# The branch gates' projection of a hybrid layer by Strassen's scheme (7 quarter products for 8), with the first expert weights loaded late

## The chip, the cores and the metric

One core of a Trainium2 chip runs the whole layer as one program. The metric is the device time of one execution in microseconds; the median of three executions of the kernel before is 576.35 us. Everything is float32.

## What is computed

One layer for 256 tokens of width 1024, cut to what matters here:

```python
h = rmsnorm(x, norm_g)                          # 256 x 1024
aq, ak, av, ao, ai, af, bq, bk, bv, cq, ck, cv, gates = split(h @ w_in)   # gates: 3 x 1024 columns
ha, hb, hc = mlstm(...), band_attention(...), diff_attention(...)         # 256 x 512 each
g = sigmoid(gates).reshape(S, 3, 1024)
y = g[:, 0] * (ha @ w_br[0]) + g[:, 1] * (hb @ w_br[1]) + g[:, 2] * (hc @ w_br[2])
x = x + y @ w_o
x = x + hier_moe(rmsnorm(x, norm2_g))           # 32 experts, 3 MB of weights each, 2 per token
```

The change concerns `gates`: h (256 x 1024) times 3072 columns of w_in.

## The kernel before

**Memory.** Everything lives in a few large SBUF tensors. `stream` holds two slots of 4096 floats per partition for weight blocks of 2 MB (1024 rows x 512 columns); `early`, `expert0`, `gates`, `mid`, `cst` hold activations first and expert weights later. `ring` is a list of 20 places of 1 MB each ("chunks") in these tensors, through which all 96 expert weight matrices pass; the first three places of it are the three thirds of `expert0`.

**Projection in slots.** The tensor engine (PE) walks a list of 33 pieces: 4 conv, 2+2+2+2 value, 1 small, 8 norm pieces, and last 12 gate pieces (numbers 21 to 32). A gate piece makes 256 columns of `gates`, transposed, as one PSUM bank of 128 x 512: two halves of 128 columns each, and for each 8 matmuls (k = 0 to 7) with a 128x128 block of weights as the stationary operand and hT (128 rows of h transposed, all 256 tokens) as the moving one (L1617). The two banks `piece_ps` take turns. A float32 matmul shows in the trace as two weight loads and two matmul instructions, so a gate piece is 32 instructions, while the program's order lists it as 16. Units of attention (4 of A, 4 of C, 8 of B) run inside the same slots: unit u has its scores in slot 12+u, its probabilities turned one slot later, its values two slots later. So slots 21 to 29 hold gate pieces and steps of attention units on PE, 30 to 32 gate pieces alone.

```python
for i in range(NP + DRAIN + 1):
    unit_steps(i)                                # scores of unit i-12, turn of i-13, values of i-14 ...
    ...
    ins = pe.matmul(ps[:, SEQ*half:SEQ*half+SEQ], w[:, k, P*ch:P*ch+P], hT[:, k, :], start=(k == 0), stop=(k == KD-1))
```

**The other engines in a gate slot.** The scalar engine (ACT) copies the bank into `gates` (L948), for the first 7 gate pieces as a plain copy whose sigmoid is taken later, in slot 28, after a table switch (L854). The vector engine (DVE) adds biases and takes row maxima of the scores (L1075), waits for ACT's exponentials (L903) and scales them (L1126 to L1131). GpSimd (POOL) has nothing to do in gate slots.

**After the gates** come 12 branch pieces (L1640, three weight blocks of 4 pieces each, order A, C, B; DVE multiplies each by its gate at L1251, POOL adds at L793), then the output projection (L1697, two weight blocks), routing, and the expert stage (L491 to L619), in which the two engines work on pairs of experts.

**Transfers.** One queue, that of the sync engine (SP), issues nearly all of them in program order. Weight block n of the projection waits until the block that held its slot (n-2) has been used (L692). Chunks 0 to 2 are issued after block 3; chunks 3 to 5 after the last branch block and one half of the output weights (L703); the other half of the output weights is issued when the second branch block has been used; chunks 6 and 7 follow, then 8 to 14 once the last branch piece has been multiplied, 15 to 19 at later points, and from then on a chunk is issued whenever the chunk that held its place has been used.

Of the kernel before, what the change touches and what calls it, by code (L numbers as in the profile page):

```python
# [25 lines left out]
ALU = mybir.AluOpType  # L26
# [5 lines left out]
P = 128  # L32
# [114 lines left out]
def build_hybrid_layer(nc, x, norm1_g, w_in, a_conv_w, a_conv_b, a_gate_bias, a_out_norm_g,  # L147
# [4 lines left out]
    with ctx:  # L152
# [3 lines left out]
        def sem(name):  # L156
            return ctx.enter_context(nc.semaphore(name))
# [40 lines left out]
        slots_w = [stream[:, n * 4096:(n + 1) * 4096] for n in range(2)]  # L198
# [38 lines left out]
        ring = (places(expert0, 0, 3) + places(early, 0, 3) + places(early, 5 * CHUNK_FLOATS, 1)  # L237
# [59 lines left out]
        block_in = [sem("block_in0"), sem("block_in1")]  # L297
# [10 lines left out]
        csig_ready, conv_ready = sem("csig_ready"), sem("conv_ready")  # L308
        gate_ready, outgate_ready = sem("gate_ready"), sem("outgate_ready")
# [64 lines left out]

        def block_sb(n, k):

            mem = slots_w[n % 2] if n < n_in + 4 else early[:, EXPERT_FLOATS:EXPERT_FLOATS + 4096]
            return mem.rearrange("p (k n) -> p k n", k=k)
# [4 lines left out]
        late_gates = [i for i in gate_pieces if i < SIG_SLOT]  # L383
# [12 lines left out]
        def gate_of(g):  # L396

            return gates[:, 2 * SEQ * g:2 * SEQ * (g + 1)]

# [277 lines left out]
        with nc.Block() as block:  # L677
            @block.sync
            def _(sp):
                for t in range(TT):  # L680
                    sp.dma_start(xs[:, t, :], x[0, P * t:P * t + P, :]).then_inc(x_in[t], 16)
                for n, key in enumerate(blocks[:-1]):
                    if n >= 2:
                        sp.wait_ge(piece_done, last_piece[n - 2] + 1)
                    src_ap, k = block_source(key)
                    if n == 0:

                        sp.dma_start(block_sb(n, k)[:, :, 0:SEQ], src_ap[:, :, 0:SEQ]).then_inc(half_in, 16)
                        sp.dma_start(block_sb(n, k)[:, :, SEQ:], src_ap[:, :, SEQ:]).then_inc(block_in[n % 2], 16)
                        load_rest(sp)  # L690
                        continue
                    sp.dma_start(block_sb(n, k), src_ap).then_inc(block_in[n % 2], 16)  # L692
                    if n == 1:
                        load_tables(sp)
                    if n == 3:
                        for j in range(3):
                            load_chunk(sp, j)
                    if n == n_in + 2:
# [6 lines left out]
                        for j in range(3, 6):  # L705
                            load_chunk(sp, j)
# [47 lines left out]
            def _(pool):  # L754
                pool.memset(warm, 0.0).then_inc(warm_ready, 1)
                pool.memset(w_if[:, :, :], 0.0).then_inc(w_if_zero, 1)
                for i in range(NP + 1):
# [15 lines left out]
                    if i >= 1 and i - 1 < NP and PIECES[i - 1][1] == "ao":  # L773
# [3 lines left out]
                        pool.tensor_tensor(out_gate[:, g, :], out_gate[:, g, :], ga, ALU.mult).then_inc(outgate_ready, 1)  # L777
                    if i == IG + 1:
# [21 lines left out]
            def _(act):  # L800
# [32 lines left out]
                for i in range(NP + DRAIN + 1):  # L833
# [14 lines left out]
                    if i == SIG_SLOT:  # L848

                        act.preload_act_table_set(SIGMOID_SET)  # L850
                        for p in late_gates:
                            n = PIECES[p][2]
                            act.wait_ge(bank_free[p % 2], freed(p))
# [74 lines left out]
                    if i < NP:  # L928
                        kind, name, n = PIECES[i]
                        ps = piece_ps[i % 2]  # L930
                        act.wait_ge(piece_done, i + 1)
# [852 lines left out]
```

## Time and profile before

| what | value |
|---|---|
| three executions | 575.68, 576.35, 578.49 us |
| the profiled execution | 576.26 us, of which 574.2 us are the span from its first to its last instruction |
| granted PE clock over the span | 0.999 |
| gate pieces, first start to last end | 179.2 to 271.6 us |
| branch pieces | 271.6 to 313.1 us |
| output projection, its inserted routing steps included | 313.1 to 346.0 us |
| expert stage | 351 to 570 us |

All times are read from the span's start. A line number such as L1617 is that of the kernel before. "Busy" of PE counts pipelined matmuls whose ends are modelled, so two instructions in a row overlap in the records; the distance between starts (the pitch) tells the rate, and the chain of waits gives it as duration over count.

### The profile page before, as it was taken

Reading aid. Unit: us, or ns where it says so; the run is one execution under the profiler, and the core shown is the slowest. Engines: PE = TensorE matmul, PEld = TensorE weight load, DVE = VectorE, ACT = ScalarE, POOL = GpSimd, SP = SyncE. Lnnn points to the kernel's source line nnn. Section 1 sums busy time; section 2 is a strip of 40 time slices with the busy share of each in tenths; the row PEclk is TensorE's granted clock in tenths of the full one; section 3 lists DMA queues with packets and bytes.
Section 4 is the critical chain, followed back from the end, with each engine's and each line's share of the span. In section 5 each row is a group of like instructions: output and inputs, shape, how many; then the busy total and the mean of one; then the engine's idle time right before and its main releaser. Section 6 shows DMA issues by size and latency. Waiting matters only on the chain.

```text
span 574.2 us, 8495 instructions
## 1 busy us (share of the span) xinstructions
PE 562.3 (98%) x3384; PEld 368.3 (64%) x3384; DVE 139.3 (24%) x518; ACT 121.9 (21%) x312; POOL 39.4 (7%) x42
## 2 busy tenths in 40 slices
PE   8999999999999999999999999999999999999985
PEld 5874588678857888888887467644555555444451
DVE  3440202234432221000111135233111112122212
ACT  3101212335553222501000114211111111111111
POOL 0013501100110000000033000000000000000000
PEclk9999999999999999999999999999999999999999
DMA  9959334442144322343499926799999999999982
GB/s 266 312 189 385 128 124 147 146 147 79 69 148 146 131 85 95 131 146 148 153 391 406 421 92 250 272 422 420 420 420 420 420 420 421 420 420 422 420 372 76
DMA packets 41462, 150.72 MB, mean 263 GB/s; under 512 B 6300, under 2 KB 8908, under 8 KB 29004
## 3 DMA queue, kind: packets, MB, share of 16 engines
q1 hardware_dynamic: 40640, 149.51, 66.8%
q8 instruction: 29, 0.48, 0.3%
q10 hardware_dynamic: 780, 0.62, 0.3%
q14 instruction: 13, 0.11, 0.1%
HBM read 149.07 MB, written 1.05 MB: 261 GB/s over the span
## 4 chain that ended last, share of the span: by engine, by line
PE 91%; DMA 5%; DVE 1%; ACT 1%; SPq 0%; issue 0%; DVEq 0%
PE piece L1617 29%; PE piece L1602 10%; PE sum_ps L537 7%; PE score L537 7%; PE piece L1640 7%; PE piece L1697 5%; DMA gates<-in_w_e_up_dram 5%; PE score L590 4%; PE piece L608 4%; PE outT_ps L590 4%; PE score L1487 2%; PE sum_ps L491 1%; PE sum_ps L1568 1%; PE turn_ps L1504 1%; PE score L491 1%; DMA xs<-in_x_dram 1%
## 5 line engine op out<-in xcount | busy, mean ns | idle before, releaser
L1617 PE MATMUL piece<-mid,stream 128*128 128x256 f32 x768 | 170.5, 380 | 0.7 <-DVE mid L1027 0.5
L1617 PEld LDWEIGHTS piece<-mid,stream 128*128 128x128 f32 x768 | 144.5, 190 | 23.3 <-issue 4.2
L1602 PE MATMUL piece<-stream,mid 128*128 128x512 f32 x128 | 56.9, 594 | 0.7 <-ACT stream L940 0.7
L1602 PEld LDWEIGHTS piece<-stream,mid 128*128 128x128 f32 x128 | 23.8, 190 | 28.8 <-issue 27.2
L1640 PE MATMUL piece<-mid,stream 128*128 128x256 f32 x192 | 41.6, 379 | 0.0
L1640 PEld LDWEIGHTS piece<-mid,stream 128*128 128x128 f32 x192 | 36.5, 190 | 5.0
L608 PE MATMUL piece<-work 64*128 64x512 f32 x52 | 25.7, 615 | 0.3 <-ACT work L599 0.3
L537 PE MATMUL score<-early,work 128*64 128x256 f32 x144 | 25.2, 381 | 0.5 <-DMA early<-in_w_e_up_dram 0.5
L599 ACT COPY work<-score 128x512 f32<-128x512 f32 x16 | 9.4, 586 | 61.9 <-PE score L590 54.5
L537 PE MATMUL sum_ps<-mid,work 128*64 128x256 f32 x128 | 21.6, 381 | 0.3 <-DMA mid<-in_w_e_gate_dram 0.3
L537 PE MATMUL sum_ps<-early,work 128*64 128x256 f32 x112 | 21.7, 381 | 0.0
L948 ACT ACTIVATE gates<-piece 128x512 f32<-128x512 f32 x12 | 7.2, 597 | 64.2 <-PE piece L1617 64.2
L526 DVE COPY work<-stream 128x256 f32 x56 | 12.7, 288 | 31.5 <-issue 31.4
L793 POOL TENSOR_TENSOR mid<-mid,work 128x512 f32<-128x512 f32 x8 | 10.1, 1264 | 136.8 <-DVE work L1251 136.8
L537 PEld LDWEIGHTS score<-early,work 128*64 128x64 f32 x144 | 15.6, 137 | 5.7 <-issue 1.7
L903 ACT ACTIVATE work<-work,st 128x128 f32<-128x128 f32 (+1 forms) x40 | 17.4, 449 | 2.2 <-DVE st L1091 2.2
L567 DVE COPY work<-score 128x256 f32<-128x256 f32 x8 | 3.4, 425 | 59.5 <-PE score L560 59.5
L567 DVE COPY work<-sum_ps 128x256 f32<-128x256 f32 x8 | 3.4, 425 | 58.0 <-PE sum_ps L560 58.0
L537 PEld LDWEIGHTS sum_ps<-early,work 128*64 128x64 f32 x112 | 13.0, 137 | 6.7 <-issue 2.5
L537 PEld LDWEIGHTS sum_ps<-mid,work 128*64 128x64 f32 x128 | 13.5, 137 | 5.1 <-issue 2.1
L764 POOL TENSOR_TENSOR early<-work,mid 128x512 f32<-128x512 f32 x8 | 10.3, 1287 | 92.0 <-ACT mid L917 92.0
L1251 DVE TENSOR_TENSOR mid<-piece,gates 128x512 f32<-128x512 f32 x4 | 2.8, 691 | 52.1 <-PE piece L1640 52.1
(323 smaller groups left out, 807.8 us busy)
## 6 DMA issues: line engine op xcount, KB each, us to landing
stream<-in_w_in_dram SPq DMA_DIRECT2D x15, 2048.0 KB, 7.8
early<-in_w_e_up_dram SPq DMA_DIRECT2D x11, 1024.0 KB, 19.6
early<-in_w_e_gate_dram SPq DMA_DIRECT2D x9, 1024.0 KB, 22.3
mid<-in_w_e_gate_dram SPq DMA_DIRECT2D x9, 1024.0 KB, 14.6
early<-in_w_e_down_dram SPq DMA_DIRECT2D x9, 1024.0 KB, 27.1
stream<-in_w_e_down_dram SPq DMA_DIRECT2D x8, 1024.0 KB, 23.0
expert<-in_w_e_gate_dram SPq DMA_DIRECT2D x7, 1024.0 KB, 15.0
gates<-in_w_e_up_dram SPq DMA_DIRECT2D x7, 1024.0 KB, 16.1
```

Source lines behind the costliest of these rows:

```text
L491: ins = pe.matmul(up[TWIN * e:TWIN * e + TWIN, D_EXPERT * part:D_EXPERT * (part + 1)], (xw, xw_second)[t][e // 2][:, k, TWIN * (e % 2):TWI ...
L526: dve.tensor_copy(xw[i][:, :, TWIN * t:TWIN * t + TWIN], xg[:, :, bass.ds(offs[i][t], TWIN)]).then_inc(S["xw_ready"], 1)
L537: ins = pe.matmul(up[WIN * i:WIN * i + WIN, D_EXPERT * part:D_EXPERT * (part + 1)], xw[i][:, k, :], turned_in(places_in[i])[:, k, :], star ...
L590: ins = pe.matmul(down_ps[half][out_at:out_at + TWIN, :], hidT[:, in_at:in_at + TWIN], rows_in(down_in[i])[:, f, 512 * half:512 * half + 5 ...
L608: ins = pe.matmul(acc_ps[t][half][:, :], selT[rows, :], ysb[rows, 512 * half:512 * half + 512], start=first(m), stop=False)
L764: pool.tensor_tensor(qk[:, at:at + 2, :].rearrange("p n t -> p (n t)"), ug[n % 2], rs_w[n % 2], ALU.mult).then_inc(qk_ready, 1)
L903: last = act.activation(ap, ap, ACT.Exp, bias=nm[z][:, col:col + 1], **kw)
L1487: ins = pe.matmul(ps[:, at:at + seen], q[:, tokens:tokens + 128], k[:, 0:seen], start=True, stop=True)
L1602: ins = pe.matmul(ps[:, :], hT[:, k, P * n:P * n + P], w[:, k, :], start=(k == 0), stop=(k == KD - 1))
L1617: ins = pe.matmul(ps[:, SEQ * half:SEQ * half + SEQ], w[:, k, P * ch:P * ch + P], hT[:, k, :], start=(k == 0), stop=(k == KD - 1))
L1640: ins = pe.matmul(piece_ps[i % 2][:, SEQ * half:SEQ * half + SEQ], w[:, k, P * ch:P * ch + P], branchT[:, BRANCH_ORDER[j // 4], k, :], sta ...
L1697: ins = pe.matmul(piece_ps[i % 2][:, :], yT[:, k, P * t:P * t + P], w[:, k, :], start=(k == 0), stop=(k == KD - 1))
```

## The change

A gate piece W (1024 x 256) times h (1024 x 256 tokens) is cut in quarters: W in two halves of rows (k 0 to 3, 4 to 7) and of columns, h in two halves of rows and of tokens. Seven products of quarters (Winograd's form of Strassen's scheme) replace eight. Each product is 4 matmuls with 128 moving columns. For them

- h needs four sums of quarters, made once by DVE in slot 9 (`h_sums`, in the memory where yT will be),
- each gate piece needs four sums of weight quarters, a slot ahead: POOL makes s1 and, in place in the weight block, s3; DVE makes s2 and s4 (`weight_sums`),
- three products go to the bank `sum_ps`, which ACT copies to `work` (`shared_of`); four go to the piece's own bank; DVE adds all together in four operations (`sum_products`), with one small sum by POOL (`shared_pair`),
- every sigmoid is taken in place from the sums: for pieces 21 to 26 in slot 28, for the later ones a slot after their own.

Weight blocks of the gates and branches use a third slot, `expert0[:, 0:4096]`, and the sums of weights sit in `early` and `expert0` at 4096. So no expert chunk is loaded at block 3 any more; chunks 0 to 3 are issued when the branch blocks have been issued and the attention is over, 4 and 5 when the first branch block has been used. The ring has the same 20 places with the first six in another order.

```diff
-        slots_w = [stream[:, n * 4096:(n + 1) * 4096] for n in range(2)]
+        slots_w = [stream[:, 0:4096], stream[:, 4096:8192], expert0[:, 0:4096]]
+        quarters = [mem[:, 4096:4096 + 3 * 512].rearrange("p (j k n) -> p j k n", j=3, n=P) for mem in (early, expert0)]
+        h_sums = mid[:, 6144:8192].rearrange("p (j k n) -> p j k n", j=4, n=P)
...
-        ring = (places(expert0, 0, 3) + places(early, 0, 3) + places(early, 5 * CHUNK_FLOATS, 1)
+        ring = (places(early, 0, 3) + places(expert0, 2 * CHUNK_FLOATS, 1) + places(expert0, 0, 2) + places(early, 5 * CHUNK_FLOATS, 1)
...
+        home = [n % 2 for n in range(first_gates)] + [2, 0, 1, 2, 0, 1] + [2, 1, 0, 1]
...
+        def quarter(i, cols, ks):
+
+            at = SEQ * (PIECES[i][2] % 2) + P * cols
+            return block_sb(piece_block[i], KD)[:, 4 * ks:4 * ks + 4, at:at + P]
...
-                    if n >= 2:
-                        sp.wait_ge(piece_done, last_piece[n - 2] + 1)
+                    if same_home(n) is not None:
+                        sp.wait_ge(piece_done, last_piece[same_home(n)] + 1)
...
-                    if n == 3:
-                        for j in range(3):
-                            load_chunk(sp, j)
                     if n == n_in + 2:
...
                         sp.wait_ge(hx_ready, len(normed))
-                        for j in range(3, 6):
+                        for j in range(4):
+                            load_chunk(sp, j)
+                        sp.wait_ge(piece_done, last_piece[n_in] + 1)
+                        for j in range(4, 6):
                             load_chunk(sp, j)
...
+                    if i + 1 in gate_pieces:
+                        g, b = gate_pieces.index(i + 1), piece_block[i + 1]
+                        s1 = quarters[g % 2][:, 0]
+                        pool.wait_ge(block_in[home[b]], 16 * turn_of(b))
+                        pool.wait_ge(piece_done, i)
+                        pool.tensor_tensor(s1, quarter(i + 1, 1, 0), quarter(i + 1, 1, 1), ALU.add).then_inc(w_sums_p, 1)
+                        pool.wait_ge(w_sums_p, 2 * g + 1)
+                        pool.tensor_tensor(quarter(i + 1, 1, 0), quarter(i + 1, 0, 0), quarter(i + 1, 1, 0), ALU.subtract).then_inc(w_sums_p, 1)
+                    if i in gate_pieces:
+                        g = gate_pieces.index(i)
+                        pool.wait_ge(shared_read, g + 1)
+                        pool.tensor_tensor(shared_pair(g), shared_of(g)[:, P:2 * P], shared_of(g)[:, 2 * P:3 * P], ALU.add).then_inc(shared_sum, 1)
...
                         elif kind == "gate":
-                            if n == 0:
-                                act.wait_ge(bias_ready, 12)
-                            func = ACT.Copy if i in late_gates else ACT.Sigmoid
-                            act.activation(gate_of(n), ps[:, :], func).then_inc(bank_free[i % 2], 1)
+                            act.wait_ge(shared_done, n + 1)
+                            if n >= 2:
+                                act.wait_ge(z_ready, n - 1)
+                            act.copy(shared_of(n), sum_ps[:, 0:384]).then_inc(shared_read, 1)
+                    if i >= SIG_SLOT and i - 1 < NP:
+                        n = PIECES[i - 1][2]
+                        act.wait_ge(z_ready, n + 1)
+                        act.activation(gate_of(n), gate_of(n), ACT.Sigmoid).then_inc(gate_ready, 1)
...
+                def weight_sums(i):
...
+                    dve.tensor_tensor(s2, s1, quarter(i, 0, 0), ALU.subtract).then_inc(w_sums_v, 1)
+                    dve.wait_ge(w_sums_v, 2 * g + 1)
+                    dve.tensor_tensor(s4, quarter(i, 0, 1), s2, ALU.subtract).then_inc(w_sums_v, 1)
+
+                def sum_products(i):
...
+                    dve.tensor_tensor(both, ps[:, 3 * P:4 * P], got[:, 0:P], ALU.add).then_inc(z_step, 1)
+                    dve.tensor_tensor(z[:, 0:3 * P], ps[:, 0:3 * P], got, ALU.add).then_inc(bank_free[i % 2], 1)
+                    dve.wait_ge(shared_sum, n + 1)
+                    dve.wait_ge(z_step, 2 * n + 1)
+                    dve.tensor_tensor(z[:, 3 * P:4 * P], shared_pair(n), both, ALU.add).then_inc(z_step, 1)
+                    dve.wait_ge(bank_free[i % 2], freed(i))
+                    dve.tensor_tensor(z[:, P:3 * P].rearrange("p (j n) -> p j n", j=2), z[:, P:3 * P].rearrange("p (j n) -> p j n", j=2),
+                                      both.unsqueeze(1).to_broadcast([P, 2, P]), ALU.add).then_inc(z_ready, 1)
...
+                    if i - 1 in gate_pieces:
+                        sum_products(i - 1)
+                    if i + 1 in gate_pieces:
+                        weight_sums(i + 1)
+                    if i == IG + 3:
...
+                        dve.tensor_tensor(h_sums[:, 0], hT[:, 0:4, P:], hT[:, 0:4, 0:P], ALU.subtract).then_inc(h_sums_ready, 1)
...
+                        elif kind == "gate":
+                            s1, s2, s4 = (quarters[n % 2][:, j] for j in range(3))
...
+                                for k in range(4):
+                                    ins = pe.matmul(out, w_part[:, k, :], h_part[:, k, :], start=start and k == 0, stop=stop and k == 3)
...
+                            else:
+                                pe.wait_ge(shared_read, n)
+                            product(sum_ps[:, 0:P], quarter(i, 0, 0), h[0][0], True, True)
+                            pe.wait_ge(w_sums_p, 2 * n + 2)
+                            product(sum_ps[:, P:2 * P], s1, h_sums[:, 0], True, True)
+                            product(sum_ps[:, 2 * P:3 * P], quarter(i, 1, 0), h_sums[:, 2], True, True).then_inc(shared_done, 1)
+                            product(ps[:, 0:P], quarter(i, 0, 1), h[1][0], True, True)
+                            product(ps[:, 2 * P:3 * P], quarter(i, 1, 1), h_sums[:, 3], True, True)
+                            pe.wait_ge(w_sums_v, 2 * n + 2)
+                            product(ps[:, 3 * P:4 * P], s2, h_sums[:, 1], True, True)
+                            ins = product(ps[:, P:2 * P], s4, h[1][1], True, True)
```

**On PE**, the end of slot 23 and slot 24 ( `score`, `turn_ps` and `value_ps` rows are steps of attention units). Before:

```order
L1617 MATMUL piece<-mid,stream 128x256 x16
L1487 MATMUL score<-early 128x128 x2
L1487 MATMUL score<-early 128x256 x2
L1504 MATMUL turn_ps<-cst,work 128x128 x3
L1617 MATMUL piece<-mid,stream 128x256 x16
```

And now:

```order
L1692 MATMUL piece<-mid,early 128x128 x8
L1571 MATMUL score<-early 128x128 x2
L1571 MATMUL score<-early 128x256 x2
L1588 MATMUL turn_ps<-cst,work 128x128 x3
L1692 MATMUL sum_ps<-mid,stream 128x128 x4
L1692 MATMUL sum_ps<-mid,expert 128x128 x4
L1692 MATMUL sum_ps<-mid,stream 128x128 x4
L1692 MATMUL piece<-mid,stream 128x128 x8
L1692 MATMUL piece<-mid,expert 128x128 x8
```

Sixteen matmuls of 256 moving columns have become 28 of 128, each still with a 128x128 block of weights to load; the attention steps stand where they stood.

**On SP**, from the last projection blocks to the chunks behind the output weights. Before:

```order
L443 DMA expert<-in_w_e_gate_dram 128x2048 x3
L692 DMA stream<-in_w_in_dram 128x8x512 [waits piece_done] x12
L692 DMA stream<-in_w_branch_dram 128x4x1024 [waits piece_done] x3
L703 DMA early<-in_w_out_dram 128x8x512 [waits sc_read,pv_done]
L443 DMA early<-in_w_e_gate_dram 128x2048 [waits hx_ready]
L443 DMA early<-in_w_e_up_dram 128x2048 x2
L692 DMA stream<-in_w_out_dram 128x8x512 [waits piece_done]
```

And now:

```order
L721 DMA stream<-in_w_in_dram 128x8x512 [waits piece_done] x2
L721 DMA expert<-in_w_branch_dram 128x4x1024 [waits piece_done]
L721 DMA stream<-in_w_branch_dram 128x4x1024 [waits piece_done] x2
L729 DMA early<-in_w_out_dram 128x8x512 [waits sc_read,pv_done]
L472 DMA early<-in_w_e_gate_dram 128x2048 [waits hx_ready]
L472 DMA early<-in_w_e_gate_dram 128x2048 x2
L472 DMA expert<-in_w_e_gate_dram 128x2048
L472 DMA expert<-in_w_e_up_dram 128x2048 [waits piece_done]
L472 DMA expert<-in_w_e_up_dram 128x2048
L721 DMA stream<-in_w_out_dram 128x8x512 [waits piece_done]
```

Three chunks have moved from the first projection blocks to the place between the branch blocks and the second half of the output weights. The last branch block now waits for a slot that gate pieces used, no longer for the first branch block.

**On DVE**, one slot of a B unit that holds a gate piece. Before:

```order
L1075 ISA work,st<-score,early 128x128 [waits tp_done,sc_done]
L1075 ISA st 128x1
L1075 ISA work,st<-score,early 128x256
L1075 ISA st 128x1
L1085 TENSOR_SCALAR st<-st 128x2 [waits sc_read,v_step]
L1126 RECIPROCAL st<-st 128x2 [waits ex_done]
L1129 TENSOR_SCALAR work<-work,st 128x128 [waits v_step]
L1131 TENSOR_SCALAR work<-work,st 128x256
```

And now, from the last two of these rows on:

```order
L1200 TENSOR_SCALAR work<-work,st 128x128 [waits v_step]
L1202 TENSOR_SCALAR work<-work,st 128x256
L1097 TENSOR_TENSOR mid<-piece,work 128x128 [waits shared_read,piece_done]
L1098 TENSOR_TENSOR gates<-piece,work 128x384
L1101 TENSOR_TENSOR gates<-work,mid 128x128 [waits z_step,shared_sum]
L1103 TENSOR_TENSOR gates<-gates,mid 128x256 [waits bank_free1]
L1086 TENSOR_TENSOR early<-early,stream 128x512 [waits w_sums_p]
L1088 TENSOR_TENSOR early<-stream,early 128x512 [waits w_sums_v]
```

Six operations have been added to the slot: four that put the piece before together and two that make weight sums for the next one.

## Rows read from the trace of the kernel before

**Rows 1.** The page: engines' busy time; transfer rate in 40 slices of 14.4 us.

```profile
PE 562.3 (98%) x3384; PEld 368.3 (64%) x3384; DVE 139.3 (24%) x518; ACT 121.9 (21%) x312; POOL 39.4 (7%) x42
...
GB/s 266 312 189 385 128 124 147 146 147 79 69 148 146 131 85 95 131 146 148 153 391 406 421 92 250 272 422 420 420 420 420 420 420 421 420 420 422 420 372 76
```

**Rows 2.** Chain that ended last, in order of time: start, duration, what.

```profile
236.11 6.91 PE piece L1617 x32
...
243.82 27.82 PE piece L1617 x128
271.64 41.44 PE piece L1640 x192
313.08 14.73 PE piece L1697 x34
```

**Rows 3.** Timeline of PE in slot 14 (L1517, L1518 left out): start, duration, what.

```profile
112.08 0.39 PE L1516 MATMUL value_ps<-early,work 128*128 128x128 f32 x2
...
112.75 1.45 PE L1602 MATMUL piece<-stream,mid 128*128 128x512 f32 x3
```

**Rows 4.** The same chain, where other matmuls with a 128x128 load each stand.

```profile
331.55 1.71 PE sum_ps L1655 x16
...
371.05 0.89 PE turn_ps L1719 x8
371.95 0.89 PE value_ps L1719 x8
```

**Rows 5.** Groups of instructions by line and form: busy us, mean ns, idle before.

```profile
L1251 DVE TENSOR_TENSOR work<-piece,gates 128x512 f32<-128x512 f32 x8 | 5.5, 691 | 22.1 <-PE piece L1640 22.1
L578 DVE TENSOR_TENSOR work<-work 128x128 f32<-128x128 f32 x16 | 4.7, 292 | 2.5 <-PE value_ps L608 2.0
L554 DVE TENSOR_TENSOR work<-sum_ps,work 128x256 f32<-128x256 f32 x8 | 3.4, 424 | 0.3
L793 POOL TENSOR_TENSOR mid<-mid,work 128x512 f32<-128x512 f32 x8 | 10.1, 1264 | 136.8 <-DVE work L1251 136.8
```

**Rows 6.** Windows, piece start to piece start of slots 24 and 25 (columns: us, PE, PEld, DVE, ACT, POOL busy).

```profile
204.16:212.20 8.04, 8.04 (x45) 6.68 (x43) 1.81 (x11) 2.23 (x7) 0.00 (x0) 1.00 0.02 2
212.20:220.64 8.44, 8.44 (x45) 7.00 (x45) 1.16 (x6) 1.96 (x6) 0.00 (x0) 1.00 0.69 248
```

**Rows 7.** Timeline of DVE in slot 24.

```profile
203.72 0.29 DVE L1075 CUSTOM_DVE_ANT_0 work<-score,early 128x128 f32<-128x128 f32 x1 [5.72 <-PE score L1487]
...
205.86 0.17 DVE L1126 RECIPROCAL st<-st 128x2 f32<-128x2 f32 x1 [1.23 <-ACT work L903]
...
206.26 0.35 DVE L1131 TENSOR_SCALAR work<-work,st 128x256 f32<-128x256 f32 x1
```

**Rows 8.** Timeline around 60 us: tiny DVE sums while POOL works.

```profile
56.13 6.58 POOL L783 TENSOR_TENSOR early<-gates,cst 128x256 f32<-128x256 f32 x8
...
59.48 0.81 DVE L1177 TENSOR_TENSOR st<-st 128x8 f32<-128x8 f32 x1
```

**Rows 9.** DMA issues: engine, count, KB each, us from issue to landing (three windows).

```profile
stream<-in_w_branch_dram SPq DMA_DIRECT2D x1, 2048.0 KB, 8.0
...
early<-in_w_e_up_dram SPq DMA_DIRECT2D x2, 1024.0 KB, 15.6
...
stream<-in_w_out_dram SPq DMA_DIRECT2D x1, 2048.0 KB, 13.5
```

**Rows 10.** Timeline of SP's queue: issues around the output weights.

```profile
290.26 1.20 SPq L443 DMA_DIRECT2D early<-in_w_e_up_dram x2
299.30 0.38 SPq L692 DMA_DIRECT2D stream<-in_w_out_dram x1
```

**Rows 11.** Windows of the second branch block (same columns; last: GB/s).

```profile
285.40:299.30 13.90, 13.90 (x66) 12.24 (x65) 2.76 (x4) 0.00 (x0) 3.79 (x3) 1.00 0.94 346
```

**Rows 12.** Chain near its end: start, duration, what.

```profile
524.21 26.44 DMA gates<-in_w_e_up_dram
```

**Rows 13.** What PE waited for: total us, times, longest.

```profile
PE sum_ps L537 <- DMA gates<-in_w_e_up_dram: 1.3, 1, 1.3
```

More of the change, by code:

```diff
@@ L373, in block_source, with turn_of, same_home @@
             return w_in[0].rearrange("(k p) n -> p k n", p=P)[:, :, at:at + 512], KD
+        first_gates = blocks.index(("g", 0))
+        home = [n % 2 for n in range(first_gates)] + [2, 0, 1, 2, 0, 1] + [2, 1, 0, 1]
+        def turn_of(n):
+            return home[:n + 1].count(home[n])
+        def same_home(n):
+            return max((m for m in range(n) if home[m] == home[n]), default=None)
         def block_sb(n, k):
-            mem = slots_w[n % 2] if n < n_in + 4 else early[:, EXPERT_FLOATS:EXPERT_FLOATS + 4096]
+            mem = slots_w[home[n]] if n < n_in + 4 else early[:, EXPERT_FLOATS:EXPERT_FLOATS + 4096]
             return mem.rearrange("p (k n) -> p k n", k=k)
@@ L382, in build_hybrid_layer @@
         gate_pieces = [i for i, p in enumerate(PIECES) if p[0] == "gate"]
-        late_gates = [i for i in gate_pieces if i < SIG_SLOT]
+        late_gates = [i for i in gate_pieces if i < SIG_SLOT - 1]
         IG = [p[0] for p in PIECES].index("igate")
@@ L398, in gate_of, with shared_of, shared_pair @@
             return gates[:, 2 * SEQ * g:2 * SEQ * (g + 1)]
+        def quarter(i, cols, ks):
+            at = SEQ * (PIECES[i][2] % 2) + P * cols
+            return block_sb(piece_block[i], KD)[:, 4 * ks:4 * ks + 4, at:at + P]
+        def shared_of(g):
+            return work[:, 512 * (g % 2):512 * (g % 2) + 384]
+        def shared_pair(g):
+            return work[:, 512 * (g % 2) + 384:512 * (g % 2) + 512]
         def piece_of(name, half):
@@ L930, in _ @@
                         ps = piece_ps[i % 2]
-                        act.wait_ge(piece_done, i + 1)
+                        if kind != "gate":
+                            act.wait_ge(piece_done, i + 1)
                         if kind == "norm":
@@ L1243, in _ @@
                     p = gate_pieces[j]
-                    if p in late_gates:
-                        dve.wait_ge(gate_ready, late_gates.index(p) + 1)
+                    if True:
+                        dve.wait_ge(gate_ready, gate_pieces.index(p) + 1)
                     else:
@@ L1602, in _, with product @@
                                 ins = pe.matmul(ps[:, :], hT[:, k, P * n:P * n + P], w[:, k, :], start=(k == 0), stop=(k == KD - 1))
+                        elif kind == "gate":
+                            s1, s2, s4 = (quarters[n % 2][:, j] for j in range(3))
+                            def product(out, w_part, h_part, start, stop):
+                                for k in range(4):
+                                    ins = pe.matmul(out, w_part[:, k, :], h_part[:, k, :], start=start and k == 0, stop=stop and k == 3)
+                                return ins
+                            h = [[hT[:, 4 * ks:4 * ks + 4, P * t:P * t + P] for t in range(TT)] for ks in range(2)]
+                            if n == 0:
+                                pe.wait_ge(h_sums_ready, 4)
+                                pe.wait_ge(rs_ready, len(norm_pieces))
+                            else:
[9 more added lines that the diff above has]
+                            ins = product(ps[:, P:2 * P], s4, h[1][1], True, True)
                         else:
@@ L1683, in _ @@
                     pe.wait_ge(zg_ready, 11 + j) if j < 2 else pe.wait_ge(x1_ready, j - 1)
-                    pe.wait_ge(*((last_block_in, 16) if half else (block_in[b % 2], 16 * (b // 2 + 1))))
+                    pe.wait_ge(*((last_block_in, 16) if half else (block_in[home[b]], 16 * turn_of(b))))
                     w = block_sb(b, KD)
```

30 lines of the change are left out of this document (24 added, 6 removed).

## The prediction

> **What bounds the kernel now.** I read the page first: PE is busy 562.3 of 574.2 us, the other engines 7 to 24% [rows 1]. The list of PE's waits has one entry above 1 us outside the start, 1.3 us for an expert's weights [rows 13]. So every microsecond taken from PE's instruction stream counts, as long as nothing else takes its place. Then I read the chain that ended last in order of time: from slot 28 on it runs through the gate pieces, the branch pieces and the output projection on PE without a break [rows 2]. The transfer rate tells the other half: it is low while the gates are made, high for three slices from 287 us, then one slice stands at 92 GB/s, and from 373 us to the end it is 420 GB/s in every slice [rows 1]. There the expert stage takes weights about as fast as they come, and near the end the chain even passes through a transfer [rows 12].
>
> **The term that matters: PE's time for a gate piece.** Before, four pieces in a row take 27.82 us for 128 instructions, 0.2173 us each, so a piece of 32 costs 6.955 us [rows 2]. After, a piece is 28 matmuls, 56 instructions, each with its own 128x128 load and 128 moving columns. That shape stands in the trace: six such instructions from 112.08 to 112.75 us, pitch 0.112 us, with satisfied waits ahead of the first [rows 3], and sixteen from 371.05 to 371.95 + 0.89 = 372.84 us, also 0.112 us [rows 4]. I take 0.1118: 56 x 0.1118 = 6.26 us a piece. Twelve pieces: 83.5 - 75.1 = 8.3 us less. The bound below: a piece alone takes 6.91 us for 32 [rows 2], so 128 columns cost 0.108; at that pitch a piece would take 6.05 us and the gain be 10.9 us. The bound above is the last rival.
>
> Why not more or less: sixteen instructions with the same load but only 36 moving columns take 1.71 us, 0.107 each [rows 4]. So the weight load alone already costs 0.107 us, streaming 128 columns costs about 0.108, and the two overlap. The saving is an eighth of the columns less what the load side adds; smaller quarters would gain nothing.
>
> **Waits inside the piece.** PE now waits at up to three places in a piece (for the copy of the last piece's shared products, for POOL's sums, for DVE's sums). If all are long satisfied, there is no price [rows 3]. A border between two pieces with two satisfied waits costs 27.82/4 - 6.91 = 0.045 us [rows 2]. I take one such price a piece, 0.5 us in all. The worst, a whole exposed load of some 0.11 us at all 36 places, is 4 us.
>
> **DVE, POOL and ACT in a gate slot.** DVE is busy 1.2 to 1.8 of some 8.2 us now [rows 6]. Added are six sums. By form: 128 columns 0.292 twice, 256 columns 0.424, 512 columns at most 0.691 twice, 384 columns between 0.424 and 0.691, say 0.56 [rows 5]: 2.95 us, and 4.15 us if all cost 0.691. DVE does not only compute: its loop through a B slot, from the scores to the last scaling with ACT's exponentials between (a wait of 1.23 us), lasts from 203.72 to 206.61, 2.9 us [rows 7]. Together 5.9 us, at most 7.05. A unit slot, now 8.04 and 8.44 us long [rows 6], shrinks by 0.7 to 7.3 and 7.7. So it fits, and the results are wanted late: the weight sums a slot later, the freed bank a slot later. POOL adds two sums of 1.264 us [rows 5] and a small one, below 3 us of an idle slot. ACT copies 384 columns where it copied 512 and takes five more separate sigmoids, all in slots where it has over 5 us free [rows 6]. The sums of h in slot 9 are four DVE operations of at most 0.69 us beside a piece of 6.9 us on PE. All this I cost at nothing; its cover is PE's own piece, and it would cost its excess over the slot if the cover went (the second rival).
>
> **Transfers.** Three chunks less at 40 us: nobody on PE waited there for a transfer, so nothing comes of it. The third slot lets a gate block come earlier; also nothing. The tight place is the output weights. Before, their half was issued at 299.30 us and landed 13.5 us later [rows 9, 10], at 312.8, with PE starting on them at 313.08 [rows 2]: 0.3 us to spare. After, the gates end at 271.64 - 7.8 = 263.8 us, and the second and third branch block, the other half of the output weights, and chunks 0 to 3 are issued at once, chunks 4 and 5 at 277.6: in all 3 x 2.1 + 6 x 1.05 = 12.6 MB ahead of the half in question, which is issued 27.7 us behind the gates, at 291.5. At 420 GB/s [rows 1] that is 30.0 us, plus 2.9 us until a first block lands (8.0 us for 2.1 MB [rows 9], of which 5 at that rate): 296.7. The half itself took 6.9 us behind the last chunk ahead of it (chunks issued at 290.26 and landed 15.6 us later, 305.9 [rows 9, 10]), so it lands at 303.6, and PE wants it at 271.64 - 7.8 + 41.44 = 305.3. It holds, by 1.7 us. At the 346 GB/s of the window before [rows 11] it would land at 310.0: a stall of 4.7 us. I take none; that is the upper bound. The first branch block has its own early slot, the second lands about 272 and is wanted at 277.6. Behind the output weights the chunks 8 to 14 follow as before, into the slice that stands at 92 GB/s, so the late 3.1 MB (7.5 us at 420 GB/s) fit in its 11 idle microseconds, and from the routing on, where chunks are issued by what PE has used, everything is the old picture 7.8 us earlier.
>
> **Sum.** 8.3 - 0.5 = 7.8 us off the profiled execution, 576.26 us with its 574.2 us span; it stands 0.1 us from the median of the runs, so against 576.35: **568.5 us**.
>
> **Rivals.**
> *The output weights come late.* For: the margin of 1.7 us rests on a rate. Against: the three slices of the burst from 287 us run at 391, 406 and 421 GB/s [rows 1], and at 400 it would still be in time. Price up to 4.7 us: 570 to 573. Chance 0.12.
> *DVE becomes the bound (slower).* A sum of 8 elements takes 0.81 us on DVE while POOL works on operations of its own [rows 8]: DVE is held up by POOL. If each of DVE's two weight sums, or the two small SBUF sums, waits out one of POOL's 1.264 us, the loop becomes at most 7.05 + 2.5 = 9.6 us against a slot of 7.5: 2.1 us in each of the seven slots 21 to 27, and without attention 6.7 against 6.3 in five, 16.6 us: 585 us. It starts to cost at a loop of 7.5 us and decides for slower from 9.1 (11 us lost in seven slots). Against it: the expected loop is 5.9, and POOL's sums begin when the slot does, while DVE is at its scores. Chance 0.07.
> *The gain is handed back to the transfers.* If the last 200 us are a race of 420 GB/s and the three late chunks simply lengthen it, 7.5 us return: 576. For: the rates and the chain's end [rows 1, 12]. Against: the idle slice ahead of it. It comes true if that slice's room is gone. Chance 0.08.
> *PE's waits expose loads*: 4 us back, 572. Chance 0.05.
> *Loads don't overlap at this size.* Then an instruction costs 0.107 + 0.108 and the gates 144.5 us in place of 83.5: 637 us. This very shape speaks against it [rows 3, 4]. Chance 0.02.
> A rule in the Trainium skill stands behind that last case: "TensorE: Matmul & The Clock Gate", section "The mechanism", says that a weight load overlaps matmuls in flight only where it goes to other rows of the array; every load here covers all rows, so by it the sum would be the 637 us above. The trace disagrees: its loads of all 128 rows are hidden [rows 3, 4].
> Behind the DVE case stands "SBUF — State Buffer", section "Who interferes with whom": a VectorE instruction with two SBUF inputs and a GpSimd instruction that reads SBUF lock each other out for a whole instruction. Four of the six new sums are of that kind, both of POOL's too; the trace agrees [rows 8], and by it the time would move towards 585.
>
> **How the numbers follow.** Forecast 0.66, with its own range 565.5 to 570. The range given leaves out the slow and the neutral cases: 565.5 (pitch 0.108) to 574 (late weights and exposed loads together) holds about 0.83. No change means within 0.5%, 2.9 us, about what a measurement here can tell. Faster by more, below 573.5: 0.66 + 0.12 + 0.05 = 0.83. Same: 0.09, nearly all the neutral case. Slower: 0.08, DVE, loads.
>
> **What would show it.** Gate pieces of 56 instructions in 6.2 to 6.3 us on PE; four in a row near 25.1 us; gates ending near 263.8; no entry of PE waiting for DVE, ACT or POOL above 0.3 us; the output weights landing ahead of PE's start on them; from there every stage as long as before. Wrong would be: a pitch above 0.12, DVE idle time in gate slots gone, or an expert stage that has grown.

## The result

The changed kernel takes 568.37 us (median of 4, 567.94 to 568.42) against 577.32 us for the kernel before in the same session (4 runs): ratio 0.9845, 95% interval 0.9816 to 0.9875. On a second chip the same pair gave 568.18 against 576.83, ratio 0.9847 (0.9831 to 0.9864). The profiled execution is 568.35 us with a span of 566.6, against 576.26 and 574.2: 7.9 us less, where 7.8 were forecast. The medians lie 9.0 us apart in the first session and 8.7 on the second chip, because the medians of the kernel before there, 577.32 and 576.83, are higher than the 576.35 that the forecast started from. The 7.9 us are those of the two traces, and it is these that the account below explains.

The page of the changed kernel, to be compared with [rows 1], gives the engines' busy time and the transfer rate by slices of 14.2 us:

```profile
PE 554.5 (98%) x3672; PEld 371.2 (66%) x3672; DVE 186.3 (33%) x594; ACT 123.7 (22%) x317; POOL 78.1 (14%) x78
...
GB/s 268 301 188 162 137 145 149 149 149 18 280 149 120 119 120 121 149 120 95 407 416 381 403 8 300 315 419 421 420 419 422 419 421 420 419 420 420 420 357 78
```

There are 288 more PE instructions and less PE time. DVE has 47 us more work, POOL 39. The burst of transfers ahead of the expert stage begins a slice earlier (slice 20 of 40 had 153 GB/s, now 407), and the quiet slice behind it is quieter (92 before, now 8).

The chain that ended last (start, duration, what), where [rows 2] stood before:

```profile
179.39 2.68 PE sum_ps L1692 x24
...
238.73 2.88 PE sum_ps L1692 x24
241.61 3.57 PE piece L1692 x32
245.18 2.68 PE sum_ps L1692 x24
247.86 3.57 PE piece L1692 x32
...
260.37 3.57 PE piece L1692 x32
263.94 41.44 PE piece L1747 x192
305.38 14.59 PE piece L1805 x34
```

A gate piece is 24 instructions into the shared bank and 32 into its own. From 245.18 to 263.94 are three pieces, 6.25 us each, 0.1117 us per instruction. The gate stage lasts from 179.39 to 263.94, 84.55 us. Before, it began here and ended at 271.64 [rows 2]:

```profile
179.23 6.91 PE piece L1617 x32
```

That was 92.41 us, so it is 7.86 less. From its end to the end of the span it is 302.7 us now and 302.6 before: nothing is given back. PE's waits (total us, times, longest) have no new entry in the gate slots; the three longest are those of the kernel before, in other line numbers:

```profile
PE outT_ps L1537 <- POOL work L784: 1.3, 1, 1.3
PE sum_ps L566 <- DMA gates<-in_w_e_up_dram: 1.3, 1, 1.3
PE piece L1686 <- ACT stream L982: 0.7, 1, 0.7
```

The next rows are the windows of slots 24 and 25 (us, busy time of PE, PEld, DVE, ACT, POOL) and of one slot with no attention. Weight loading (PEld) is busy 6.91 of 7.39 us in slot 24, against 6.68 of 8.04 in [rows 6], and all of the time in the slot with no attention:

```profile
202.35:209.74 7.39, 7.39 (x69) 6.91 (x67) 6.05 (x17) 2.22 (x7) 2.81 (x4) 1.00 0.02 3
209.74:217.52 7.78, 7.78 (x69) 7.33 (x70) 4.10 (x13) 1.84 (x6) 3.66 (x4) 1.00 0.77 270
...
251.43:257.69 6.26, 6.26 (x59) 6.26 (x58) 4.37 (x6) 1.01 (x2) 3.43 (x3) 1.00 0.00 0
```

### The profile page after: what moved, and what is told of

It is laid out like the page before. It is cut to its first block, busy times and chain, and to the rows that moved or that the text cites. A ratio compares the mean times of both kernels' runs of the same rounds, so it can differ in the third digit from the quotient of the medians.

```text
span 566.6 us, 9234 instructions
## 1 busy us (share of the span) xinstructions
PE 554.5 (98%) x3672; PEld 371.2 (66%) x3672; DVE 186.3 (33%) x594; ACT 123.7 (22%) x317; POOL 78.1 (14%) x78
## 4 chain that ended last, share of the span: by engine, by line
PE 91%; DMA 6%; DVE 1%; ACT 1%; SPq 0%; issue 0%; DVEq 0%
PE piece L1724 15%; PE piece L1686 10%; PE piece L1692 8%; PE sum_ps L566 8%; PE score L566 7%; PE piece L1747 7%; PE sum_ps L1692 6%; PE piece L1805 5%; DMA gates<-in_w_e_up_dram 5%; PE score L619 4%; PE piece L637 4%; PE outT_ps L619 4%; PE score L1571 2%; PE sum_ps L520 1%; PE sum_ps L1652 1%; PE turn_ps L1588 1%
## 5 line engine op out<-in xcount | busy, mean ns | idle before, releaser
L1724 PE MATMUL piece<-mid,stream 128*128 128x256 f32 x384 | 85.7, 380 | 0.7 <-DVE mid L1073 0.5
L1724 PEld LDWEIGHTS piece<-mid,stream 128*128 128x128 f32 x384 | 72.2, 190 | 13.2 <-issue 3.6
L1747 PE MATMUL piece<-mid,stream 128*128 128x256 f32 x128 | 27.8, 379 | 0.0
L1747 PEld LDWEIGHTS piece<-mid,stream 128*128 128x128 f32 x128 | 24.3, 190 | 3.3
L566 PE MATMUL score<-early,work 128*64 128x256 f32 x112 | 21.7, 381 | 0.0
L1692 PE MATMUL piece<-mid,expert 128*128 128x128 f32 x160 | 19.2, 275 | 0.0
L1692 PEld LDWEIGHTS piece<-mid,expert 128*128 128x128 f32 x160 | 18.5, 192 | 0.0
L566 PEld LDWEIGHTS score<-early,work 128*64 128x64 f32 x112 | 13.0, 137 | 7.8 <-issue 2.5
L1277 DVE TENSOR_SCALAR work<-piece,par 128x512 f32<-128x512 f32 x8 | 6.0, 752 | 35.9 <-ACT work L978 35.9
L1692 PE MATMUL sum_ps<-mid,stream 128*128 128x128 f32 x128 | 17.2, 277 | 0.0
## 6 DMA issues: line engine op xcount, KB each, us to landing
gates<-in_w_e_up_dram SPq DMA_DIRECT2D x7, 1024.0 KB, 15.9
```

The source lines that it names most:

```text
L566: ins = pe.matmul(up[WIN * i:WIN * i + WIN, D_EXPERT * part:D_EXPERT * (part + 1)], xw[i][:, k, :], turned_in(places_in[i])[:, k, :], star ...
L1692: ins = pe.matmul(out, w_part[:, k, :], h_part[:, k, :], start=start and k == 0, stop=stop and k == 3)
L1724: ins = pe.matmul(ps[:, SEQ * half:SEQ * half + SEQ], w[:, k, P * ch:P * ch + P], hT[:, k, :], start=(k == 0), stop=(k == KD - 1))
L1747: ins = pe.matmul(piece_ps[i % 2][:, SEQ * half:SEQ * half + SEQ], w[:, k, P * ch:P * ch + P], branchT[:, BRANCH_ORDER[j // 4], k, :], sta ...
```

## The experiments

My theory: the gain is PE's shorter instruction stream in the gate pieces alone, seven eighths of the work at a pitch that the weight load sets; everything else is covered. Rivals: the rearranged transfers bring it (or cost something); the sums' cover is thin; the columns set the pitch. Ratios are to the kernel before on the same chip in the same session. Eleven kernels ran.

### Layout and queue alone

The kernel before, with these parts of the change and none of the products:

```diff
-        slots_w = [stream[:, n * 4096:(n + 1) * 4096] for n in range(2)]
+        slots_w = [stream[:, 0:4096], stream[:, 4096:8192], expert0[:, 0:4096]]
...
-                    if n == 3:
-                        for j in range(3):
-                            load_chunk(sp, j)
...
-                        for j in range(3, 6):
+                        for j in range(4):
+                            load_chunk(sp, j)
+                        sp.wait_ge(piece_done, last_piece[n_in] + 1)
+                        for j in range(4, 6):
+                            load_chunk(sp, j)
```

> The kernel before with the memory and the queue of the changed kernel alone: third weight slot in expert0, ring in the new order, chunks 0 to 5 loaded late; the gate pieces stay as they were (16 matmuls of 256 columns). If the gain is PE's stream alone, the time is that of the kernel before, 576 to 577 us (ratio 1.00 within 0.3%), gate pieces 6.95 us each, and the expert stage as long as before. If the gain came from earlier blocks or the rearranged transfers, it shows here: 568 to 570. If the three late chunks cost something that the products paid for, this is up to 7.5 us slower, 584.

575.81 us against 576.40, ratio 0.9991 (0.9981 to 1.0001), and its last four gate pieces take 27.82 us, as in [rows 2]. So by themselves the new layout and queue bring at most 1.1 us (the interval's lower end) and cost nothing that can be measured. The rival in which the late chunks take 7.5 us back falls.

### Eight products in place of seven

The kernel before, each gate matmul cut in two by tokens:

```diff
+                                    if kind == "gate":
+                                        continue
                                     ins = pe.matmul(ps[:, SEQ * half:SEQ * half + SEQ], w[:, k, P * ch:P * ch + P], hT[:, k, :],
                                                     start=(k == 0), stop=(k == KD - 1))
+                                for t in range(TT if kind == "gate" else 0):
+                                    for k in range(KD):
+                                        at = SEQ * half + P * t
+                                        ins = pe.matmul(ps[:, at:at + P], w[:, k, P * ch:P * ch + P], hT[:, k, P * t:P * t + P],
+                                                        start=(k == 0), stop=(k == KD - 1))
```

> The kernel before, but each gate matmul of 256 moving columns cut in two of 128, each with its own load: eight products of quarters in place of seven, no sums. My theory (pitch 0.1117 us for a load of 128x128 and 128 columns): a piece is 64 instructions, 7.15 us against 6.955, so 12 pieces cost 2.3 us more, 578.6 to 579.6 against 577.3. If splitting were free (pitch 0.1087), the time would not change; if loads were exposed beside each other, it would be tens of us slower.

579.48 us, ratio 1.0058 (1.0038 to 1.0078), 3.1 us slower. In its chain of waits:

```profile
238.10 7.15 PE piece L1624 x64
245.24 0.80 PE value_ps L1531 x8
246.04 28.78 PE piece L1624 x256
```

7.15 us for 64 instructions is 0.1117 again, and it holds over 256 in a row (28.78 us less a start of 0.19). The split by itself costs 0.24 us a piece (7.15 against 6.91), 2.9 us in all; leaving out the eighth product saves its 8 instructions, 0.89 us a piece, 10.7 us. The change is the difference, 7.8 us.

### Half the columns

The changed kernel; 64 of the 128 moving columns are left out in every gate matmul, so half of each product is not computed.

```diff
-                                    ins = pe.matmul(out, w_part[:, k, :], h_part[:, k, :], start=start and k == 0, stop=stop and k == 3)
+                                    ins = pe.matmul(out[:, 0:64], w_part[:, k, :], h_part[:, k, 0:64], start=start and k == 0, stop=stop and k == 3)
```

> The changed kernel with 64 moving columns in place of 128 in each of the 28 matmuls of a gate piece: half of the streaming, all of the weight loads. Left out: half of each product. If the load sets the pitch (0.107 us as in the router's matmuls), a piece takes 6.0 us, 12 pieces 3 us less, 565 us (ratio 0.979). If the columns set it, the pitch halves to 0.056 and the time falls by 37 us to 531, unless another engine then becomes the bound: VectorE's loop of 6.4 us a unit slot would hold the slots at 6.4, so about 550.

567.45 us, ratio 0.9845 (0.9828 to 0.9861): the ratio of the changed kernel. I had expected 3 us less from the loads at 0.107, and they are not there. Its chain:

```profile
241.03 3.57 PE piece L1692 x32
244.61 2.68 PE sum_ps L1692 x24
247.29 3.57 PE piece L1692 x32
```

The same 6.25 us with half the columns. The nine pieces that follow a step of attention are 0.05 us shorter each, and the gate stage is 84.10 us long in place of 84.55. So the columns do not set the pitch: an instruction with its own load of 128x128 takes 0.1117 us, not the 0.107 that I had read off the router's matmuls. Those sixteen in 1.71 us [rows 4] are fifteen pitches of 0.1117 and a remainder of 0.03, as the first load had been hidden behind a longer matmul. With 128 columns (0.108) the stream is just covered.

That it is the size of the load, and not a fixed price of each load and matmul, is shown by no experiment of its own, but rows of the changed kernel's expert stage speak for it. There each instruction has a load of only 128x32:

```profile
354.80 3.66 PE sum_ps L520 x64
...
359.32 3.45 PE sum_ps L520 x64
```

Sixty-four in 3.45 us are 0.054 us each, half the pitch in the gates.

### The weight sums, left out and doubled

Without the four weight sums (PE multiplies plain quarters in their place; the sums are left out of the computation):

```diff
-                        pool.tensor_tensor(s1, quarter(i + 1, 1, 0), quarter(i + 1, 1, 1), ALU.add).then_inc(w_sums_p, 1)
...
-                    if i + 1 in gate_pieces:
-                        weight_sums(i + 1)
...
-                            s1, s2, s4 = (quarters[n % 2][:, j] for j in range(3))
+                            s1, s2, s4 = quarter(i, 0, 0), quarter(i, 1, 0), quarter(i, 1, 1)
```

> The changed kernel without the four sums of weight quarters on GpSimd and VectorE; PE multiplies the plain quarters in their place, and the combination of products stays. Left out: the weight sums, so the gates are other numbers. If their cover holds, the time is that of the changed kernel, 568.4 (ratio 0.984 to 0.987 to before), with PE's pieces at 6.25 us; the VectorE operation of 2 elements (L1156, up to 1.26 us) goes back to 0.17. If the sums held PE up anywhere, this is faster by that, 1 us or more, below 567.

570.89 us, ratio 0.9905 (0.9888 to 0.9921): slower than the changed kernel, where the same time or less was expected. Its gate stage is as long as the changed kernel's (179.15 to 263.71, 84.56 us). So the weight sums hold PE up nowhere, and the loss lies elsewhere; it is taken up below.

With s4 computed twice, or five times (range(4) in the second kernel; the counts that are waited for follow):

```diff
+                    for again in range(1):
+                        dve.wait_ge(w_sums_v, 3 * g + 1 + again)
+                        dve.tensor_tensor(s4, quarter(i, 0, 1), s2, ALU.subtract).then_inc(w_sums_v, 1)
```

> The changed kernel with one weight sum (s4) computed twice on VectorE, 0.69 us more in each gate slot; its results are the same. VectorE stands idle for PE 2.4 us in two unit slots (15.2 us), so its loop is 6.4 us a slot of 7.6 and 0.69 more still fits: same time as the changed kernel, within 0.3%. If the loop were already at its limit, every 0.1 us of it would show: up to 12 x 0.69 = 8 us slower.

> The same with s4 computed five times: 2.76 us more in each gate slot. Loop 6.4 + 2.8 = 9.2 against 7.6 in the seven slots with attention, 1.6 us over each, and 4.1 + 2.8 = 6.9 to 7.2 against 6.25 in the four after them, less a slot of slack at the start: 8 to 14 us slower than the changed kernel, 577 to 582. PE's waits name VectorE. If VectorE is covered without limit as far as this, 568.

One more: 568.36 us, ratio 0.9852 (0.9835 to 0.9868), the changed kernel's time. Four more: 584.06 us, ratio 1.0122 (1.0105 to 1.0139), slower than the kernel before and 15.9 us slower than the changed kernel on the same chip, where 8 to 14 were expected. PE's waits in the latter:

```profile
PE piece L1695 <- DVE expert L1091: 5.7, 4, 1.7
PE piece L1695 <- DVE early L1091: 3.3, 4, 1.0
PE turn_ps L1591 <- DVE work L1205: 2.5, 3, 0.8
```

and its chain no longer runs on PE in the gate slots but through DVE's sums and ACT's exponentials:

```profile
214.19 0.69 DVE gates L1104
215.22 1.69 DVE early L1086
216.93 0.70 DVE early L1089
217.66 0.70 DVE early L1089
218.38 0.70 DVE early L1089
219.11 0.70 DVE early L1089
221.69 0.69 ACT work L944 x3
224.00 0.69 DVE gates L1104
```

From one L1104 to the next are 9.81 us, the loop that bounds the slot, against 7.6. That is 0.6 us more than the 6.4 + 2.8 = 9.2 that I expected. Waits behind POOL are part of it: the sum L1086 (s2) takes 1.69 us here in place of 0.68, while POOL's operation of 1.54 us runs from 214.81. So this is the mechanism of the slower rival, a loop of DVE longer than PE's slot, brought about mostly by 2.76 us more work. That its time is close to the price of that rival (585) is chance, as the rival's loop of 9.6 us was added up from other terms. The threshold lies between 0.7 and 2.8 us of added work a slot.

### All weight sums on VectorE

```diff
-                        pool.tensor_tensor(s1, quarter(i + 1, 1, 0), quarter(i + 1, 1, 1), ALU.add).then_inc(w_sums_p, 1)
...
+                    dve.tensor_tensor(s1, quarter(i, 1, 0), quarter(i, 1, 1), ALU.add).then_inc(w_sums_p, 1)
+                    dve.wait_ge(w_sums_p, 2 * g + 1)
+                    dve.tensor_tensor(quarter(i, 1, 0), quarter(i, 0, 0), quarter(i, 1, 0), ALU.subtract).then_inc(w_sums_p, 1)
```

> The changed kernel with all four weight sums on VectorE, none on GpSimd. VectorE gets 1.38 us more a slot and loses the waits behind GpSimd (L1156 took 1.1 to 1.26 us for 2 elements in place of 0.17, and s4 0.83 in place of 0.69). My theory, that GpSimd's operation holds VectorE's up: L1156 is 0.17 us in every gate slot, the loop grows by only 0.3 to 0.4, and the time is that of the changed kernel. If L1156 is slow for another reason, it stays at 1.1 to 1.26 and the loop reaches 7.8: 1 to 2 us slower.

568.52 us, ratio 0.9859 (0.9843 to 0.9876): the changed kernel's time. What it shows is a wait inside DVE. In the changed kernel's timeline of slot 24 (start, duration, engine):

```profile
202.52 1.27 POOL L814 TENSOR_TENSOR stream<-stream 128x512 f32<-128x512 f32 x1
202.66 1.16 DVE L1156 TENSOR_SCALAR st<-st 128x2 f32<-128x2 f32 x1
```

An operation of two elements lasts 1.16 us and ends with POOL's, at 203.8. In the kernel without weight sums all twelve of these operations take 0.17 us, and with the sums on DVE too (min, median, max in ns):

```profile
L1156 DVE TENSOR_SCALAR st<-st x12: 168/170/171, 131.7 to 224.6; 128x2 f32<-128x2 f32 x8, 128x4 f32<-128x4 f32 x4
```

The section "Who interferes with whom" of the Trainium skill's page "SBUF — State Buffer" gives the rule for it, an exclusive lock between the two engines for a whole instruction; the runs agree. It also says that this form of operation takes the lock only in its two-port mode, which no run here tells apart.

### The output weights later

```diff
+                    if n == n_in + 3:
+                        for j in range(6, 8):
+                            load_chunk(sp, j)
                     sp.dma_start(block_sb(n, k), src_ap).then_inc(block_in[home[n]], 16)
...
-                for j in range(6, 8):
-                    load_chunk(sp, j)
```

> The changed kernel with the last-issued half of the output weights behind chunks 6 and 7 in SP's queue (2.1 MB more ahead of it). It landed at 304.1 us for a start at 305.4, 1.3 us to spare. Theory of the tight place: landing 5.0 us later, 309 us, so PE waits 3.7 us there, and the kernel is 3 to 5 us slower than the changed one, 571.5 to 573.5. If transfers had room there, 568.3. In the first case the granted clock may fall behind the wait, as it did behind a wait of 2.05 us in the run without weight sums, and add to it.

573.91 us (median of 5), ratio 0.9962 (0.9948 to 0.9976). The DMA issues and PE's waits of its profiled execution:

```profile
stream<-in_w_out_dram SPq DMA_DIRECT2D x1, 2048.0 KB, 16.6
```

```profile
PE piece L1806 <- DMA stream<-in_w_out_dram: 3.8, 1, 3.8
```

Issued at 292.48, landed at 309.1, a wait of 3.8 us, as worked out. The profiled execution is 572.64 us, 4.3 above the changed kernel's and within the 571.5 to 573.5 expected; the median is 0.4 us beyond it. In the trace the granted clock is 1.00 behind the wait. The four other executions are 573.8 to 575.4 with a mean granted clock of 0.992 to 0.995 in place of 0.999. There the clock fell somewhere, and that it fell behind this wait is only a guess, since they have no trace.

### The reference again, and the loss without sums

The changed kernel itself, unedited, on the chip of the doubled sums:

> The changed kernel itself, as the reference for the other three on the same chip, and to see whether the run without weight sums (570.9, 2.5 us above the changed kernel although its gate stage was as short) met something of that chip. 568.4, ratio 0.985; if it is 570 to 571 here, the 2.5 us were the chip's.

568.18 us. Then the kernel without weight sums once more, and one that makes the sums but does not use them (the gates get the values of the run without sums):

```diff
-                        pool.tensor_tensor(quarter(i + 1, 1, 0), quarter(i + 1, 0, 0), quarter(i + 1, 1, 0), ALU.subtract).then_inc(w_sums_p, 1)
+                        pool.tensor_tensor(quarters[g % 2][:, 3], quarter(i + 1, 0, 0), quarter(i + 1, 1, 0), ALU.subtract).then_inc(w_sums_p, 1)
...
-                            s1, s2, s4 = (quarters[n % 2][:, j] for j in range(3))
+                            s1, s2, s4 = quarter(i, 0, 0), quarter(i, 1, 0), quarter(i, 1, 1)
```

> The run without weight sums once more, on the chip of the other two. 570 to 571 with a wait near 2 us behind 540 us if the kernel itself makes it; 568.2 if the chip did.

> All four weight sums are made on GpSimd and VectorE as in the changed kernel (s3 into a place of its own), but PE multiplies the plain quarters, as in the run without weight sums. Left out: the use of the sums, so the gates have the values of that run. That run was 2.5 us slower than the changed kernel, all of it behind 540 us: a late expert weight (a wait of 2.05 us in place of 1.3) and a granted clock of 0.66 for 5 us behind it. If the other values of the gates (other tokens per expert) are its cause, this run is at 570 to 571 too; if the missing sums or the chip are, it is at 568.3.

Without sums: 569.16 us, ratio 0.9869 (0.9853 to 0.9886), between the two times expected. Sums unused: 568.19, ratio 0.9861 (0.9845 to 0.9878). So the gates' values are not the cause: on this chip the two differ by 1.0 us, and only in whether the sums are made. On both chips the kernel without sums has this wait, 0.8 us longer than the others' 1.3:

```profile
PE sum_ps L566 <- DMA gates<-in_w_e_up_dram: 2.1, 1, 2.1
```

On the first chip the granted clock fell behind it (window, then the engines, then the clock before the last two columns):

```profile
543.00:548.00 5.00, 4.86 (x30) 3.65 (x32) 0.00 (x0) 0.00 (x0) 0.00 (x0) 0.66 1.02 423
```

and 32 instructions took 5.36 us where they take 3.67; on the second chip the same wait left the clock at 1.00. The two traces account for their own executions. On the first chip these instructions start 0.4 us later than in the changed kernel and take 1.7 us more; 1.6 us of it are left at the end of the span (568.2 against 566.6). On the second, the 32 instructions start 0.9 us later (543.47 against 542.54 in the kernel with sums unused), and the spans are 1.2 us apart. The median of the first chip, 570.89, lies 0.9 us above its profiled execution (570.01), the fastest of four; the other three have no trace, so what slowed them is not shown. Nor is it shown why the transfer takes 27.1 us without the sums and 26.3 to 26.5 in the changed kernel and in the run with the sums unused.

## Why the prediction was right

**PE's term.** Right in its mechanism. The total, 7.8 us for 7.9 measured, is as close as it is by some luck, as two small errors cancel. The pitch was taken as 0.1118 and is 0.1117, a piece 6.26 and is 6.25. But I took a piece of before as 6.955 us, 27.82 over four [rows 2], and that stretch has a start of 0.19 us in it which the new one also has (2.88 in place of 2.68); a piece was 6.91. So the term was 12 x 0.66 = 7.9, not 8.3. The steps that failed are this size and the next one.

**Waits inside the piece.** Taken as 0.5 us, from a border of 0.045 us that was the same start of 0.19 divided by four. Nothing of such waits shows: three pieces in a row take 56 x 0.1117 us each, with three waits in each.

**The lower bound.** It could not have been reached. Half the pitch of 256 columns, 0.108, is the columns' price, and the pitch with a load for each is 0.1117, also at 64 columns. That the load costs 0.107 was a misreading of [rows 4].

**DVE, POOL, ACT.** Cost nothing, as said. The loop was put at 5.9 us; DVE waits 2.4 us for PE in 15.17 us of slots 24 and 25, so it is 6.4. What the loop lacked is POOL holding up L1156, by about 1 us both times in these two slots and in five of the six times in the gate stage. The other half microsecond went the other way, as operations of DVE in a row overlap a little: in slot 24 the six sums take 2.5 us (205.54 to 208.06), where 2.95 were reckoned. Computing one sum twice and five times showed where the limit lies.

**Transfers.** The output weights were put at 303.6 us (303.7 by the terms themselves, as 8.0 less 5.0 is 3.0 and not 2.9) and landed at 291.60 + 12.5 = 304.1, wanted at 305.38: 1.3 us to spare. Pushed 5 us later in a run of its own, the block made PE wait 3.8 us. What I had wrong is where the late chunks fit: not in the quiet slice, which became quieter, but ahead of it, because the last branch block no longer waits for a slot that is freed at 285 us, so the burst begins at 264.

**The rivals.** Late output weights, exposed loads and a neutral exchange did not come. The case of loads that don't overlap is excluded by 256 instructions in a row at 0.1117 us, where it would need 0.107 + 0.108. The sentence of the Trainium skill's page "TensorE: Matmul & The Clock Gate", section "The mechanism", that has loads overlap only where they go to other rows does not hold for these loads. The same section also lets a load into the background weight buffer go ahead of matmuls in flight, and with that the trace agrees. The slower case was real, but needs over 0.7 us more work a slot.

## What to carry to other kernels

Before cutting matmuls in smaller ones, price the load and the columns apart: here an instruction with its own 128x128 float32 load costs 0.1117 us and 128 columns a little less, so Strassen's scheme at this size pays 10% per piece (6.91 to 6.25 us). With fewer moving columns it would pay nothing, as 64 of them took the same 0.1117. Sums that feed PE are free only as long as the whole loop of the engine that makes them, its waits for others included, is shorter than PE's slot: measure it by adding work until the time moves. An engine's share of busy time (24% before, 33% after) did not say that 2.8 us more per slot would turn a gain of 9 us into a loss of 7.

## What was not expected of the hardware

A matmul of 64 moving columns takes as long as one of 128 (0.1117 us an instruction) where each has its own 128x128 load. The length of PE's wait did not tell whether the granted clock fell behind it. Behind a wait of 2.05 us it was 0.66 for 5 us on one chip and 1.00 on another. Behind the wait of 3.8 us of the late output weights it was 1.00. In the trace with s4 computed five times it was 0.50 (the lower of its two levels, 1.2 GHz) from 9 to 11 us, behind waits of 0.6 and 1.2 us at the kernel's start, and four instructions there took 0.85 us in place of 0.44. An operation of DVE on two elements takes up to 1.26 us while POOL works, and 0.17 otherwise.
